# Moving the hand-over of the next expert's input one chunk earlier and the last turn of the hidden tile behind it, in an eight-expert MoE loop on one core

## What was changed

On both ScalarE and VectorE, the hand-over of the next item's input (`copy_in`, `low_in`) moves from behind the conversion of chunk 41 (at down 5, first half) to behind that of chunk 40 (at up 6, second half). The last turn of an item, `turned(MSTEPS - 1)`, moves from ahead of the conversion of chunk 41 to behind it. The work itself is the same.

```diff
@@ ScalarE
                 for c, (kind, f, half) in enumerate(ORDER):
-                    if (kind, f, half) == ("down", MSTEPS - 2, 0):
-                        turned(MSTEPS - 1)
                     if c + WRING < MCH:
                         high_moe(it, c + WRING)
...
-                    if (kind, f, half) == ("down", MSTEPS - 2, 0):
+                    if (kind, f, half) == ("up", MSTEPS - 1, 1):
                         act.wait_ge(s_mm, it * MHID + MHID)
                         copy_in(it + 1)
+                    if (kind, f, half) == ("down", MSTEPS - 2, 0):
+                        turned(MSTEPS - 1)
@@ VectorE
                     if (kind, f, half) == ("up", MSTEPS - 1, 1):
                         gated(f)
-                    if (kind, f, half) == ("down", MSTEPS - 2, 0):
-                        turned(MSTEPS - 1)
                     if c + WRING < MCH:
                         low_moe(it, c + WRING)
-                    if kind == "up" and half == 1 and f < MSTEPS - 1:
-                        gated(f)
+                    if kind == "up" and half == 1:
+                        if f < MSTEPS - 1:
+                            gated(f)
+                        else:
+                            low_in(it + 1)
                     if kind == "gate" and half == 1 and f >= 1:
                         turned(f - 1)
                     if (kind, f, half) == ("down", MSTEPS - 2, 0):
-                        low_in(it + 1)
+                        turned(MSTEPS - 1)
```

## The program it belongs to

```python
def swiglu(h, w_gate, w_up, w_down):
    return (jax.nn.silu(h @ w_gate) * (h @ w_up)) @ w_down

def moe_swiglu(h, router_w, w_gate, w_up, w_down):
    logits = (h @ router_w).astype(jnp.float32)
    top_val, top_idx = lax.top_k(logits, TOP_K)
    gates = jax.nn.softmax(top_val, axis=-1)
    combine = jnp.sum(jax.nn.one_hot(top_idx, N_EXPERTS, dtype=jnp.float32) * gates[..., None], axis=-2)
    combine = combine.astype(h.dtype)
    y = jnp.zeros_like(h)
    for e in range(N_EXPERTS):
        y = y + combine[..., e:e + 1] * swiglu(h, w_gate[e], w_up[e], w_down[e])
    return y
```

## The kernel as it stood

| | |
|---|---|
| time, three executions | 1825.31, 1830.5, 1831.42 us |
| profiled execution | 1825.31 us, span 1823.6 us |
| granted TensorE clock, mean over the span | 0.949 |
| TensorE busy | 1688.0 us (93%) |
| VectorE busy | 1294.2 us (71%) |
| ScalarE busy | 1052.8 us (58%) |
| MoE matmuls | from 824.5 us to about 1801 us, eight items |
| pitch of the 128x512 matmuls there | 0.23 us, 2.8 us a chunk of 12 |

### One profiled run, no edit

How to read it: one execution, slowest core, us unless ns; L and a number is a source line. 1 busy time by engine, 2 the same in 40 slices (tenths; PEclk the granted TensorE clock), 3 DMA queues, 4 the chain that set the end, 5 groups by cost and what they waited for, 6 DMA issues and landing times.

```text
span 1823.6 us, 24273 instructions
## 1 busy us (share of the span) xinstructions
PE 1688.0 (93%) x9295; PEld 1454.5 (80%) x9295; DVE 1294.2 (71%) x1092; ACT 1052.8 (58%) x915; POOL 73.0 (4%) x94
## 2 busy tenths in 40 slices
PE   4986989998999887949999999999999999999995
PEld 3964989998999876937878878878788788788784
DVE  3795355545954346546888888888888888888885
ACT  3534244434342146426777787786777877877773
POOL 2014000000001100010000000000000000000001
PEclk9998699999997699979999999999999999999998
DMA  6525059756566313557999999999999999999992
GB/s 236 187 69 164 1 161 335 241 171 210 166 196 220 124 44 111 204 190 255 368 357 384 367 356 393 359 365 378 360 381 367 355 393 359 364 385 355 379 370 106
DMA packets 236653, 491.70 MB, mean 270 GB/s; under 512 B 8665, under 2 KB 66137, under 8 KB 236328
## 3 DMA queue, kind: packets, MB, share of 16 engines
q1 hardware_dynamic: 227088, 456.60, 69.7%
q0 software_dynamic: 9504, 34.24, 5.7%
HBM read 463.87 MB, written 27.42 MB: 269 GB/s over the span
## 4 chain that ended last, share of the span: by engine, by line
issue 56%; PE 31%; DVE 9%; ACT 3%; DMA 1%; POOL 1%; POOLq 0%; SPq 0%; ACTq 0%; DVEq 0%
PE bank L613 7%; PE bank L614 7%; PE bank L615 7%; PE bank L893 2%; DVE WL L1395 2%; PE bank L831 1%; DVE even_CA L1454 1%; ACT WH L1109 1%; PE bank L728 1%; DVE RS L1469 1%; DMA R<-in_param 1%; DVE RS L1642 1%; PE bank L882 1%; POOL moe_rows_in L593 0%; ACT L1301 0%
## 5 line engine op out<-in xcount | busy, mean ns | idle before, releaser
L1740 DVE TENSOR_TENSOR WL<-moe_MORE,WH 128x2048 fp32r<-128x2048 f32 x192 | 439.3, 2291 | 85.8 <-ACT WH L1323 85.3
L1323 ACT ACTIVATE WH<-moe_MORE 128x2048 fp32r<-128x2048 f32 x192 | 368.5, 1923 | 149.1 <-PE bank L615 149.0
L1740 DVE TENSOR_TENSOR WL<-ring,WH 128x2048 fp32r<-128x2048 f32 x144 | 329.2, 2291 | 56.3 <-ACT WH L1323 55.3
L613 PE MATMUL bank<-WH,moe_XEH 128*128 128x512 f32 x896 | 360.2, 402 | 3.0 <-DVE moe_XEL L1746 2.3
L615 PE MATMUL bank<-WH,moe_XEL 128*128 128x512 f32 x896 | 354.3, 395 | 0.0
L614 PE MATMUL bank<-WL,moe_XEH 128*128 128x512 f32 x896 | 354.1, 395 | 0.0
L1323 ACT ACTIVATE WH<-ring 128x2048 fp32r<-128x2048 f32 x144 | 275.9, 1919 | 85.3 <-PE bank L615 85.3
L613 PE MATMUL bank<-HH,WH 128*128 128x264 f32 x960 | 283.0, 295 | 19.3 <-DVE HL L1413 18.2
L1395 DVE TENSOR_TENSOR WL<-ring,WH 128x2048 fp32r<-128x2048 f32 x80 | 181.0, 2263 | 152.1 <-ACT WH L1109 151.8
L614 PE MATMUL bank<-HL,WH 128*128 128x264 f32 x960 | 279.6, 291 | 0.0
L615 PE MATMUL bank<-HH,WL 128*128 128x264 f32 x960 | 279.1, 291 | 0.0
(11 more groups left out here) (307 smaller groups left out, 1864.6 us busy)
## 6 DMA issues: line engine op xcount, KB each, us to landing
moe_MORE<-in_moe_w_gate SPq DMA_DIRECT2D x72, 1024.0 KB, 5.9
moe_MORE<-in_moe_w_up SPq DMA_DIRECT2D x72, 1024.0 KB, 5.9
ring<-in_moe_w_down SPq DMA_DIRECT2D x64, 1024.0 KB, 6.4
moe_MORE<-in_moe_w_down SPq DMA_DIRECT2D x48, 1024.0 KB, 5.8
ring<-in_moe_w_gate SPq DMA_DIRECT2D x40, 1024.0 KB, 5.3
ring<-in_moe_w_up SPq DMA_DIRECT2D x40, 1024.0 KB, 6.2
ring<-in_w_in_odd SPq DMA_DIRECT2D x24, 1024.0 KB, 5.2
ring<-in_ffn_w_gate SPq DMA_DIRECT2D x11, 1024.0 KB, 8.1
```

The lines of the kernel that those rows point to most:

```text
L613: mm(out, lh, rh, start=start, stop=False)
L1323: func(WH[:, q % WRING, :], chunk(q), ACT.Copy).then_inc(s_hi, 1)
L1740: V.tensor_tensor(WL[:, q % WRING, :], chunk(q), full(WH[:, q % WRING, :]), ALU.subtract)\
```

## Timing with the edit

Run time went up by 1.8%.

The changed kernel takes 1862.34 us (median of four, 1860.47 to 1863.71) against 1829.89 us before (median of four): 32.4 us more, ratio 1.0179, 95% interval [1.0164, 1.0196]. The forecast was 1852 us, 1846 to 1857, so it had the direction and about two thirds of the size. The profiled execution took 1858.9 us and its span is 1857.2 us, 33.6 us over the span before; up to 820 us the two traces agree (TensorE busy 707.37 us before, 707.49 after).

A forecast was written before the change was run, and what follows sets the result against it. The prediction took TensorE to bound the expert loop, with VectorE and ScalarE having slack. New idle of 2.7 us per item over eight items, 21.6 us, added to 1830.5 gave 1852 us, range 1846 to 1857.

The forecast's parts named there:

- What bounds the loop: Expert loop: TensorE, busy 120.90 of 121 us an item, is the bound; any late operand costs its full delay.
- Who is late, and by how much: Down 6's first matmul waits for ATL, behind XEL and WL on VectorE, until 1066.2 instead of 1063.5: 2.7 us an item.
- the forecast's sum: TensorE's new idle at down 6: 2.7 us per item, eight items, 21.6 us, added to 1830.5 for 1852.
- Nothing comes back: Next item's start: first WL comes in time, about 0.3 us won, but the fourth chunk's wait grows by as much.
- the case that all waits for WL (5.6 us) vanish: Strongest way to no loss: ATL comes in its old slack and WL waits vanish, 1826 us; given little chance.

## Review

### Why the prediction had the direction right and the time too low

- **What bounds the loop: right.** The forecast said that TensorE, busy 120.90 of 121 us an item, bounds the loop, so an operand that comes late costs its full delay. It did: no wait was made up later. Down 6 starts 2.58 us late (2.81 against 0.23 us between two starts), and the whole item is 2.70 us longer.
- **Who is late, and by how much: right, the last tenth by luck.** The forecast put XEL and WL of chunk 41 ahead of ATL on VectorE and got 2.7 us of new idle time per item. The one item behind whose wait the clock did not fall takes 124.60 us against 121.90 before: 2.70 us. Eight of them are 21.6 us, the forecast's sum. But the forecast counted from where the matmul's weights are loaded to where ATL ends; from the matmul's own old start it is 2.5 us. The trace has 0.15 us more from the end of ATL (1072.32) to the matmul (1072.47), which the forecast left out.
- **Nothing comes back: right.** The forecast said that the short wait for the next item's first WL would go (0.26 us before) and the one at its fourth chunk grow. The first is gone, and the second went from 0.54 to 0.64 us by the weight loads, less than the forecast's "as much"; by the starts of the matmuls 0.11 us was won at the first (0.34 us between two starts became 0.23) and 0.11 us lost at the fourth (0.50 became 0.61). The forecast's bound for the case that all waits for WL (5.6 us) vanish, 1826 us, is a slip: 1830.5 - 5.6 is 1825.
- **The step that failed: the sum priced the wait at its own length and left TensorE's speed behind it unchanged.** It took every matmul of down 6 and after at the 0.23 us pitch (start to start) of the kernel before, where behind the loop's first matmuls no stretch at the lower clock shows (granted clock 1.00 in the item's stretch). After the change, TensorE stands still for 2.4 us by the row of its matmuls; within the wait or at the latest 1.5 us after it resumes the granted clock falls from the level of 2.4 GHz to that of 1.2 GHz, the pitch goes from 0.23 to 0.43 us for about eight matmuls, and that costs 1.52 us (126.12 against 124.60 us an item). It happened in seven of eight items: 10.6 us. With it the sum is 1829.9 + 21.6 + 10.6 = 1862.1 us, and 1862.34 us was measured; that the two agree within a few tenths is luck, as the four executions of the kernel before spread over 6 us. The range, up to 1857 us, had no room for the second loss.

The main cause of the measured 32.4 us is thus the last turn put behind the conversion of chunk 41, together with the input copy put ahead of both: TensorE waits for ATL, 2.70 us an item or 21.6 us in all, and behind seven of the eight waits its clock falls, 10.6 us more. With the input copy alone moved, the kernel took 1833.13 us against 1828.89 (0.47 us an item, no fall of the clock). With the turn alone moved it took 1853.26 us against the same 1828.89 (2.07 us of wait an item, and the clock fell behind four of eight waits in the profiled execution). With both moved and ten matmuls that feed nothing put into each wait it took 1849.98 us, 12.4 us less than the 1862.34 us without them, and the granted clock stayed at 1.00. This last run shows that the second loss comes of TensorE's standing idle, and not of the place or the operands.

The Trainium skill bears on this: its page "TensorE: Matmul & The Clock Gate", part 1 on the HAM clock gate, tells that a monitor of TensorE's activity gates its clock between 1.2 and 2.4 GHz, and that the monitor runs free of the kernel and is not reset by its start, so that the moment of a switch varies with where the first matmul falls. The runs are in keeping with this, though none of them moved the waits in time: waits of one and the same length, 1.81 us by the row of the matmuls, were followed by a fall in four cases and by none in the other four, and those of 2.4 us by a fall in seven of eight. The same page of the Trainium skill, in the section "Wait — 56ns, not 53.3ns?", gives a start-to-start time of 426.7 ns for a 512-column matmul at the lower clock; the trace shows 0.43 us (1074.29 to 1074.72).

What stays open: which of the waits are followed by a fall. The waits of 0.2 us were followed by none; nothing was run that steers the moment of the longer ones.

### What to carry to other kernels

When a change makes a saturated TensorE wait, replay the queue of the engine that feeds it to get the wait, then ask what the clock does behind it: here each wait of 2.7 us an item was mostly followed by a stretch at half clock that cost another 1.5 us, half as much again. An operation that feeds the next matmul belongs ahead of conversions that are needed one or more chunks later, and small copies for the next item behind both: with the copy alone moved ahead the kernel took 4 us more, with the feeding operation alone moved back 24 us more. If such a wait can't be removed, it may pay to fill it with matmuls that feed nothing: 80 of them gained 12 us here, though removing the wait gains 32.

### What the runs showed of the hardware that was not expected

A TensorE that had worked for over 100 us at the full granted clock was found at half clock after a single wait of 1.81 or 2.4 us. The fall often came only when TensorE was at work again: in the changed kernel the first slow matmul started at 1073.47, 1.0 us after the start at 1072.47, and at 1452.33, 1.5 us after that at 1450.85, but behind 1701.57 and 1827.65 they were slow from the first on. The length of the wait alone does not decide it: equal waits within one execution were followed by a fall and by none.
